# Expert row list: one-hot tables and matmuls in place of an id scatter and fetch

**Profile.** The page is one execution under the profiler, slowest core; times in us unless marked ns, Lnnn a source line. Parts: engine busy times, 40 slices in busy tenths (PEclk is TensorE's granted clock), DMA queues, the critical chain, the costliest instruction groups (busy, mean ns, idle before and its releaser), DMA issues. The chain is left out here.

```text
span 3049.9 us, 71157 instructions; the slowest of 8 cores (2990.9 to 3049.9 us)
## 1 busy us (share of the span) xinstructions
PE 2264.0 (74%) x23389; PEld 1195.6 (39%) x23389; DVE 1609.9 (53%) x2800; ACT 1598.5 (52%) x2992; POOL 792.1 (26%) x1059
## 2 busy tenths in 40 slices
PE   4778787688889986577788868888998528888700
PEld 2444444334334453344444433333445314444300
DVE  5667777544424354666577755333434413434378
ACT  4666565358873342366466636887333224444433
POOL 2334333110001011233343311000101244445253
PEclk9799999699999997789799969999999759999955
DMA  7525233121015269433422312000527997656599
GB/s 169 71 58 86 44 65 61 23 23 11 5 70 71 21 166 167 46 64 65 64 52 57 61 23 27 8 5 31 70 22 173 83 244 232 237 201 210 213 300 314
DMA packets 177357, 298.36 MB, mean 98 GB/s; under 512 B 114018, under 2 KB 122178, under 8 KB 170992
## 3 DMA queue, kind: packets, MB, share of 16 engines
q0 software_dynamic: 130576, 172.06, 28.9%
q1 hardware_dynamic: 46432, 121.76, 16.0%
HBM read 409.85 MB, written 117.74 MB: 173 GB/s over the span
## 5 line engine op out<-in xcount | busy, mean ns | idle before, releaser
L1475 ACT ACTIVATE m_PT<-ps 128x512 bf16<-128x512 f32 (+3 forms) x640 | 290.9, 539 | 51.2 <-PE ps L1455 28.9
L1464 PE MATMUL ps<-m_PT,m_V 128*128 128x512 bf16 (+3 forms) x640 | 225.6, 355 | 70.5 <-ACT m_PT L1475 54.8
L1555 PE MATMUL ps<-p_hT,gw_wg 128*128 128x512 bf16 x1024 | 234.8, 383 | 7.4 <-DVEq L463 7.4
L1453 PE MATMUL ps<-m_QT,m_KT 128*128 128x512 bf16 (+3 forms) x640 | 221.3, 353 | 0.1
L744 PE MATMUL ps<-p_hT,rk_wrkv 128*128 128x512 bf16 x768 | 204.4, 414 | 19.7 <-DVE r_NQ L1162 12.9
L1945 PE MATMUL ps<-e_W,e_XT 128*128 128x512 bf16 x760 | 189.1, 394 | 27.7 <-DMA e_W<-wbf,e_WI 18.7
L1596 DVE SCALAR_TENSOR_TENSOR g_t<-g_t,ps 128x512 f32<-128x512 f32 x128 | 88.0, 688 | 200.6 <-PE ps L1560 189.4
L1583 ACT ACTIVATE g_t<-ps 128x512 f32<-128x512 f32 x128 | 76.4, 597 | 216.0 <-PE ps L1555 215.9
L2080 DVE CAST e_Y<-ps 128x512 bf16<-128x512 f32 x95 | 65.7, 692 | 186.9 <-PE ps L1968 123.9
L1515 POOL DMA_DIRECT2D gw_wg<-w_in x16 | 14.3, 892 | 564.0 <-PE ps L1565 394.5
L1855 POOL DMA_INDIRECT tokd<-c_TID,c_SR x64 | 64.4, 1006 | 369.1 <-DVE c_W L1799 354.0
(11 more groups left out here) (346 smaller groups left out, 5915.4 us busy)
## 6 DMA issues: line engine op xcount, KB each, us to landing
wbf<-w_all POOLq DMA_DIRECT2D x32, 1536.0 KB, 11.1
ysd<-e_Y SPq DMA_DIRECT2D x95, 256.0 KB
n_x<-x SPq DMA_DIRECT2D x32, 512.0 KB, 9.3
g_x<-x SPq DMA_DIRECT2D x32, 512.0 KB
x1s<-o_acc SPq DMA_DIRECT2D x32, 512.0 KB, 13.3
e_XA<-x1s SPq DMA_DIRECT2D x32, 512.0 KB
out<-f_OT SPq DMA_DIRECT2D x32, 512.0 KB
gw_wg<-w_in POOLq DMA_DIRECT2D x32, 256.0 KB, 5.0
```

The source lines that it names most:

```text
L1453: ins = e.matmul(out=pt[:, c0:512], lhsT=self.KTm[h % 2][:, kb * 128:(kb + 1) * 128], rhs=self.QT[h % 2][:, qt * 512 + c0:(qt + 1) * 512], ...
L1464: e.matmul(out=po[:, c0:512], lhsT=V[:, kb, h // 2, h % 2 * 64:h % 2 * 64 + 128], rhs=self.PT[n % NPT][:, c0:512], start=kb == 0, stop=kb ...
L1475: e.activation(out=self.PT[n % NPT][:, c0:512], in_=self.R_s.bank(("s", b, n))[:, c0:512], func=AF.Exp, scale=ATT_SCALE).then_inc(*inc("at ...
L1555: ins = e.matmul(out=pt[:, :], lhsT=w[:, c, :], rhs=hTv[:, c, sl], start=c == 0, stop=c == 7)
```

**Starting point.**

- time, median of 3 runs: 3190.3 us (3055.8 to 3208.5)
- profiled execution, own time: 3051.43 us
- its span, slowest core: 3049.9 us (cores: 2990.9 to 3049.9)
- TensorE busy: 2264.0 us, 74%
- VectorE busy: 1609.9 us, 53%
- ScalarE busy: 1598.5 us, 52%
- GpSimd busy: 792.1 us, 26%
- DMA packets: 177357, of them 114018 under 512 B

**Reference program.**

```python
h = rmsnorm(x, g); cols = h @ w_in
merged = gate_rw * (rwkv7_mix(...) @ w_branch_rw) + gate_mla * (mla_mix(...) @ w_branch_mla)
x = x + merged @ w_out
h2 = rmsnorm(x, ffn_norm_g)
# group top-1 of 4, then expert top-2 of 8 in that group, dropless
order = argsort(e_flat)                       # (token, choice) pairs by expert
dest = pad_start[e_s] + (arange(A) - starts[e_s])
tok_buf = full((P,), N).at[dest].set(t_s)     # the row list: which token each row of a block takes
xb = x_pad[tok_buf]                           # blocks of rows of one expert
yb = (silu(xb @ w_gate[e]) * (xb @ w_up[e])) @ w_down[e]
out = rmsnorm(x + sum over a token's two rows of yb * gate, final_norm_g)
```

**Modification.** The id of each token is no longer stored to memory. As each group of four tiles is routed, VectorE splits a pair's slot inside its expert into a block of 128 (`blk`) and a row in it (`row`). GpSimd builds, in the second sequence's `out` stage, for each of the 64 columns of pairs a one-hot table of the row, scaled by the token's number inside its tile (`RO`), and one scaled by the tile's base (`RT`). In the plan VectorE builds one-hot tables of the final block (`BO`), and 126 accumulating matmuls make the list of 128 rows by 96 slots; two small VectorE operations turn it into `XI`. The weight lanes 0 to 2 are placed elsewhere than the tables. The clearing of the list in memory goes. Apart from that, `dve_consts`, which waits for all the constants, moves from within the first norm's loop to behind it.

```diff
+    c["iota"] = np.tile(p.astype(np.float32)[None, :], (128, 1))
...
+        m = Mem(nc, "oh", lo, lo + 32768)
+        self.RO = [m.new(f"RO{n}", 128, BF16) for n in range(64)]
+        self.RT = [m.new(f"RT{n}", 128, BF16) for n in range(64)]
+        m = Mem(nc, "bo", lo + 3 * 12288, lo + 4 * 12288)
+        self.BO = m.new("BO", 64 * 96, BF16)
         m = Mem(nc, "e", lo, hi)
-        self.W = [m.new(f"W{i}", 6144, BF16) for i in range(LANES)]
+        late = [m.new(f"W{i}", 6144, BF16) for i in range(3, LANES)]
+        self.W = [m.new(f"W{i}", 6144, BF16) for i in range(3)] + late
...
-            if i == 10:
-                self.dve_consts(v)
...
-        if b == 0:
-            e.wait_ge(*self.T.at("zi"))
-            zero = self.tokd.rearrange("(k p f) o -> k p (f o)", k=8, p=128)
-            for k in range(8):
-                e.dma_start(out=zero[k], in_=self.ZI[:]).then_inc(*self.T.dma("tok_zero", *([("tok0",)] if k == 7 else [])))
...
-        v.tensor_copy(out=self.SRf[:, 8 * G:8 * G + 8].rearrange("p (t k) -> p t k", k=2), in_=srt)
-        v.tensor_copy(out=self.SR[:, 8 * G:8 * G + 8].rearrange("p (t k) -> p t k", k=2), in_=srt).then_inc(*inc("out_dve", ("SR", G)))
+        n8 = slice(8 * G, 8 * G + 8)
+        v.tensor_copy(out=self.SRf[:, n8].rearrange("p (t k) -> p t k", k=2), in_=srt)
+        v.tensor_scalar(out=self.row[:, n8].rearrange("p (t k) -> p t k", k=2), in0=srt, scalar1=1.0 / 128.0, scalar2=-63.5 / 128.0, op0=ALU.mult, op1=ALU.add).then_inc(*inc("out_dve", ("bq", G)))
+        v.wait_ge(*at("bq", G))
+        v.tensor_scalar(out=self.blk[:, n8], in0=self.row[:, n8], scalar1=MAGIC, scalar2=-MAGIC, op0=ALU.add, op1=ALU.add).then_inc(*inc("out_dve", ("blk", G)))
+        v.wait_ge(*at("blk", G))
+        v.scalar_tensor_tensor(out=self.row[:, n8], in0=self.blk[:, n8], scalar=-128.0, in1=self.SRf[:, n8], op0=ALU.mult, op1=ALU.add).then_inc(*inc("out_dve", ("row", G)))
...
+    def place_rows(self, e, G):
+        e.wait_ge(*self.T.at("row", G))
+        p1 = self.c["own"][:, 3:4]
+        for n in range(8 * G, 8 * G + 8):
+            if n >= 2:
+                e.tensor_scalar(out=self.RT[n][:], in0=self.c["iota"][:], scalar1=self.row[:, n:n + 1], scalar2=128.0 * (n // 2), op0=ALU.is_equal, op1=ALU.mult)
+            ins = e.tensor_scalar(out=self.RO[n][:], in0=self.c["iota"][:], scalar1=self.row[:, n:n + 1], scalar2=p1, op0=ALU.is_equal, op1=ALU.mult)
+        ins.then_inc(*self.T.inc("out_pool", ("RO", G)))
+
     def pool_out(self, e, b):
-        if b == 0:
-            e.wait_ge(*self.T.at("tok0"))
-        for q in range(4):
-            G = b * 4 + q
-            e.wait_ge(*self.T.at("SR", G))
-            for n in range(8 * G, 8 * G + 8):
-                e.indirect_dma_start(out=self.tokd[:, :], out_offset=bass.IndirectOffsetOnAxis(ap=self.SR[:, n:n + 1], axis=0),
-                                     in_=self.TID[:, n // 2:n // 2 + 1], in_offset=None).then_inc(*self.T.dma("tok_scatter", ("tok", n)))
-            if b + 1 < NB and q == 0:
-                for k in range(2):
-                    ci = 12 + k
-                    e.dma_start(out=self.wl[k][:].rearrange("p (c n) -> p c n", c=8), in_=self.win[:, :, ci * 128:ci * 128 + 128]).then_inc(*self.T.dma(f"w_lora{k}", ("wl", b + 1, ci)))
-                for hp in range(2):
-                    self.rkv_weights(e, b + 1, hp)
+        if b + 1 < NB:
+            e.wait_ge(*self.T.at("row", b * 4))
+            for k in range(2):
+                ci = 12 + k
+                e.dma_start(out=self.wl[k][:].rearrange("p (c n) -> p c n", c=8), in_=self.win[:, :, ci * 128:ci * 128 + 128]).then_inc(*self.T.dma(f"w_lora{k}", ("wl", b + 1, ci)))
+            for hp in range(2):
+                self.rkv_weights(e, b + 1, hp)
+        else:
+            for G in range(8):
+                self.place_rows(e, G)
...
-        e.wait_ge(*at("tok", 63))
-        e.wait_ge(*at("TR"))
-        e.indirect_dma_start(out=self.TB[:], out_offset=None, in_=self.tokd.rearrange("(r t) o -> r (t o)", t=128),
-                             in_offset=bass.IndirectOffsetOnAxis(ap=self.TR[:, 0:1], axis=0)).then_inc(*dma("tok_rows", ("TB",)))
...
-        pt = self.take(e, self.R_xt, ("TBt",))
-        e.wait_ge(*at("TBf"))
-        e.transpose(out=pt[:, 0:128], in_=self.TBf[:], identity=self.c["ident"][:]).then_inc(*inc("exp_pe", ("TBt",)))
+        pt = self.take(e, self.R_xt, ("xil",))
+        for n in range(64):
+            if n % 8 == 0:
+                e.wait_ge(*at("RO", n // 8))
+            if n % 16 == 0:
+                e.wait_ge(*at("BO", n // 16))
+            BO = self.BO[:, n * 96:n * 96 + 96]
+            if n >= 2:
+                e.matmul(out=pt[:, 0:96], lhsT=self.RT[n][:], rhs=BO, start=False, stop=False)
+            ins = e.matmul(out=pt[:, 0:96], lhsT=self.RO[n][:], rhs=BO, start=n == 0, stop=n == 63)
+        ins.then_inc(*inc("exp_pe", ("xil",)))
...
-        v.wait_ge(*at("TB"))
-        v.tensor_copy(out=self.TBf[:], in_=self.TB[:]).then_inc(*inc("plan_dve", ("TBf",)))
-        v.wait_ge(*at("TBt"))
-        v.tensor_copy(out=self.XI[:], in_=self.R_xt.bank(("TBt",))[:, 0:128]).then_inc(*inc("plan_dve", ("XI",), ("free", "xt", ("TBt",))))
...
+        v.scalar_tensor_tensor(out=self.bi[:], in0=self.sb[:], scalar=1.0 / 128.0, in1=self.blk[:], op0=ALU.mult, op1=ALU.add).then_inc(*inc("plan_dve", ("bi",)))
+        v.wait_ge(*at("bi"))
+        BOv = self.BO[:].rearrange("p (n x) -> p n x", n=64)
+        for q in range(4):
+            n16 = slice(16 * q, 16 * q + 16)
+            v.tensor_tensor(out=BOv[:, n16, :], in0=c["iota"][:, 0:96].unsqueeze(1).broadcast_to([128, 16, 96]), in1=self.bi[:, n16].unsqueeze(2).broadcast_to([128, 16, 96]),
+                            op=ALU.is_equal).then_inc(*inc("plan_dve", ("BO", q)))
         v.tensor_tensor(out=self.SD[:], in0=self.sb[:], in1=self.SRf[:], op=ALU.add).then_inc(*inc("plan_dve", ("SD",)))
+        v.wait_ge(*at("xil"))
+        ids = self.R_xt.bank(("xil",))[:, 0:96]
+        v.tensor_scalar(out=self.none_[:], in0=ids, scalar1=0.0, scalar2=float(NB * T + 1), op0=ALU.is_equal, op1=ALU.mult).then_inc(*inc("plan_dve", ("noid",)))
+        v.wait_ge(*at("noid"))
+        v.scalar_tensor_tensor(out=self.XI[:], in0=ids, scalar=-1.0, in1=self.none_[:], op0=ALU.add, op1=ALU.add).then_inc(*inc("plan_dve", ("XI",), ("free", "xt", ("xil",))))
```

More of the change, by code:

```diff
@@ L75, in _consts @@
     own[:, 2] = p % RUN != 0
+    own[:, 3] = p + 1
     c["own"] = own
+    c["iota"] = np.tile(p.astype(np.float32)[None, :], (128, 1))
     c["rope_fq"] = fq
@@ L83 @@
 CONST_NAMES = ["ident", "mask_su", "mask_iu", "mask_ai", "mask_sl", "half_id", "blockones", "blockavg", "scanmask",
-               "allones", "ecap", "eid", "full", "own", "rope_fq", "rope_ph"]
+               "allones", "ecap", "eid", "full", "own", "rope_fq", "rope_ph", "iota"]
 def _fm(v, nchunk):
@@ L189 @@
 NAX = 6
+MAGIC = 12582912.0
 class Ring:
@@ L236, in __init__ @@
         self.out = nc.dram_tensor("out", [NB * T, D], F32, kind="ExternalOutput").ap()
-        self.tokid = nc.dram_tensor("tokid", [128, 32], I32, kind="ExternalInput").ap()
         self.h2s = nc.dram_tensor("h2s", [NB * T, D], BF16, kind="Internal").ap()
@@ L241, in __init__ @@
         self.wbf = nc.dram_tensor("wbf", [4096, 6144], BF16, kind="Internal").ap()
-        self.tokd = nc.dram_tensor("tokd", [32 * CAP, 1], I32, kind="Internal").ap()
         self.bank = [st.enter_context(nc.psum_tensor(f"ps{i}", [128, 512], F32)) for i in range(8)]
@@ L267, in place @@
         self.SRf = m.new("SRf", 64, F32)
-        self.SR = m.new("SR", 64, I32)
+        self.row = m.new("row", 64, F32)
+        self.blk = m.new("blk", 64, F32)
         self.W12 = m.new("W12", 64, F32)
-        self.TID = m.new("TID", 32, I32)
-        self.ZI = m.new("ZI", 128, I32)
         self.EQ = m.new("EQ", 2048, BF16)
@@ L397, in place @@
         self.dg = m.new("dg", 96, F32)
[L398 to L401, removed]
+        self.bi = m.new("bi", 64, F32)
+        self.none_ = m.new("none", 96, F32)
+        self.XI = m.new("XI", 96, I32)
         self.WI = m.new("WI", 96, I32)
@@ L509, in pool_setup @@
                 e.dma_start(out=self.pv[n][:], in_=self.wd[n]).then_inc(*dma("consts"))
-        e.dma_start(out=self.TID[:], in_=self.tokid).then_inc(*dma("consts"))
         e.dma_start(out=self.brt[:], in_=self.wd["b_rt"].partition_broadcast(128)).then_inc(*dma("consts", ("consts",)))
@@ L517, in dve_setup @@
         v.memset(self.eps[:], 1e-6).then_inc(*inc("setup_dve", ("eps",)))
-        v.memset(self.ZI[:], NB * T).then_inc(*inc("setup_dve", ("zi",)))
         v.memset(self.tiny[:], 1e-24)
@@ L602, in dve_norm @@
                 self.norm_keep(v, b, i - 1, self.R_all)
-            if i == 10:
-                self.dve_consts(v)
+        self.dve_consts(v)
     def pe_norm(self, e, b):
@@ L2020, in dve_plan @@
         v.wait_ge(*at("ce"))
```

(16 more changed lines are left out.)

**Forecast.** Bound taken: one serial stretch between last routing and first expert product. Gains of 16 us at the expert start, 4 us from constants and 4 us from fewer stores, together about 24 us, gave 3166 us, range 3018 to 3192.

**Outcome.** New time over old: 0.964, so faster.

The changed kernel took 2939.9 us (median of 4 runs, 2935.9 to 2954.8) against 3123.1 us for the kernel before (median of 4 runs, 3047.7 to 3208.5). The ratio of the changed kernel to the kernel before is 0.964, with a 95% interval of 0.958 to 0.970: 3.6% faster.

What follows compares the result with a forecast made beforehand.

Steps and rivals of the forecast that it cites:

- Fewer four-byte stores between the two sequences may give another 4 us.: Between the first and second sequence: dropping the id stores there was claimed to gain another 4 us.
- The wait for the ids, 16 us of the sum: Last routing to first expert product: GpSimd's 23.82 us wait for scattered ids goes, gaining 10 to 20 us, say 16.
- the first part: Before the expert start: the row list is ready, so the first row gather goes out, only 2 to 8 us earlier.
- The second part: At the first row gather: rows no longer queue behind weights that have just started, 8 to 12 us more.
- The weight gathers at once, the row list 16 us of matmuls later.: In the plan: weight gathers start near 2447, 22 us earlier; 126 matmuls take 16 us, list ready near 2464 to 2470.
- One-hot tables hidden, at 0.41 us each.: Before the plan: GpSimd's 16 last one-hots, about 0.41 us each, end by 2441 and stay hidden.
- Constants, 4 us.: First norm: VectorE's 9.03 us mid-loop wait for constants moves behind the loop; x loads still pace tiles, gaining 4 us.
- The other side.: Tables on GpSimd at 1.5 us each last 189 us; weight gathers some 60 us later, about 3250 us; slower 5%.

**Why the prediction was wrong.**

**The outcome and its cause.** The kernel became 3.6% faster (ratio 0.964) where 0.8% was forecast, 24 us of 3190. The main cause is that the 64 stores of ids, 8192 pieces of 4 bytes packed side by side in one list in memory, are gone: while they were carried out they held up the large loads and stores of the two output stages. With these stores put back alone into the changed kernel, unread and not waited for, the kernel took what the kernel before takes (ratio 1.001, 0.996 to 1.006). With the same 64 instructions issued but all indices out of range, so that nothing is written, it stood at 0.969. The writing is thus worth 3.2%, and the issuing on GpSimd the small rest.

**The step that failed: "Fewer four-byte stores between the two sequences may give another 4 us."** This term of the sum was mis-sized many times over. From the first output projection of the first sequence to the second sequence's mixing the gain was 34.8 us in the mean over the cores. From the second sequence's first output projection to the plan, for which nothing was counted, it was 24.3 us. That is 59 us where the sum had 4; the second sequence's stages between gained 8.8 us more, whose cause was not looked for. I looked for the stores where an engine waits for them by name, which is one place, GpSimd's 23.82 us ahead of the list's fetch. Their larger price was in waits that bear other names: VectorE for the load of `x`, ScalarE and TensorE for VectorE. Three rows of the kernel before pointed there: the store of a 512 KB tile took 13.3 us to land in the median; VectorE idled 12.37 us for a load of `x` that was issued among eight stores of ids and took 27 us to land; and in the second output stage the packets took 0.83 of the DMA engines' time at 128 GB/s, where the slices of the expert stage reach 201 to 314 GB/s. High share with few bytes is the sign.

**The wait for the ids, 16 us of the sum.** The sum had 2 to 8 us for the first row gather going out earlier, and 8 to 12 us for its rows no longer queueing behind weights. From the plan to the first expert product the gain was 17.2 us, so the size is right, but by luck. In the mean over the cores the first row gather goes out 18.0 us after the weight indices, where it was 32.0 us: 14 us from the first part. The second part hardly came, since the row gather again goes out right behind three weight gathers: from its issue to the first use of its rows it took 14.0 us, before 15.6 us. On core 1, whose rows the forecast was read from, the whole stretch gained only 8 us.

**The weight gathers at once, the row list 16 us of matmuls later.** In fact the gathers start 14 us after their indices, with GpSimd still at its tables. The 126 matmuls are no bottleneck: they run from 2365.1 us to about 2372.5 us, most of that in step with VectorE's four comparisons. They were priced at 0.126 us each; they went out 0.08 us apart at a granted clock of 0.50, the lower level (1.2 GHz), and 0.042 us apart from 2369.0 us on, at 0.99, the higher one; TensorE had idled until 2365.1 us and worked without a pause from there. The four comparisons took 6.86 us, as priced (four at 1.7 us).

**One-hot tables hidden, at 0.41 us each.** This was wrong by nearly two: 0.71 and 0.79 us each. The price came from another operation on GpSimd with the same tile shape; the operation differs, and the row did not carry over. With 126 tables GpSimd works about 95 us in the second output stage and ends 12.6 us after the weight indices are ready (2370.7 against 2358.1 us on core 1). Three of the last tables took 2.39, 3.68 and 3.49 us, 7.4 us more than the usual for the three, beside VectorE's operations on two operands. The tables are the new end of the plan, and with the cheap matmuls behind them the row list is ready 15.3 us after the weight indices (mean over the cores), a little sooner than the 18 to 24 us of the forecast.

**Constants, 4 us.** Right in kind and nearly in size: mixing 1 starts 5.0 us earlier than before, and with the constants alone put back it starts 6.6 us later.

**The other side.** Its condition, 1.5 us for one table on GpSimd, did not hold. Its sum was also off: it had the tables begin near 2340 us, which is where the second sequence's first ids were stored, while the tables of the first sequence can be made from the stage's start on (2285 us in the kernel before; in the changed kernel both begin at 2232 us); 189 us from there end near 2474 us, 5 us later than the weight gathers went out before, and not 60.

**What stays open.** Ids of 4 bytes, each 512 bytes from the next, cost little (0.977 against 1.001 when packed). Whether the packed ids are slow since several of them fall into the same 512 bytes, or since the whole list then covers a narrow range of memory, was not told apart: the spreading changed both. Why single large packets then take over 1 us is not shown either. The Trainium skill, "DMA: Bandwidth & Descriptors", section "Specifications", says that a transfer under 512 bytes makes the DMA engine read, modify and write. The run with 512-byte pieces agrees that large pieces are harmless (0.967), and the spread ids show that smallness alone is the lesser part here. Whether the wait for the last store cost anything of its own in the kernel before is not shown; in the run where it was put back it cost nothing that could be seen, but there the tables stood ahead of it.

**What to carry to other kernels.**

Price small scattered stores by what they do to the other traffic, not only by their issue and by who waits for them: compare DMA share with GB/s in their stretch, and look at the landing times of the large transfers beside them. A transfer that nobody waits for still costs those who wait for others. If a table of 4-byte entries has to be scattered to memory, keep it in the chip by one-hot products as here, or set the entries 512 bytes apart, which took back most of the cost with one multiplication; nothing read the list back in that run, so what a spread list costs its reader was not measured. When GpSimd is given work ahead of gathers that it has to issue, price that work by a row of the same operation, since its end becomes the gathers' start, and look at what VectorE does at the same time.

**What the runs showed of the hardware.**

- 64 indirect stores of 128 ids of 4 bytes each, packed in a list, cost an 8-core kernel 3.2% between writing and not writing (1.001 against 0.969). The same stores spread to one id in 512 bytes stood at 0.977, and with pieces of 512 bytes at 0.967. The ratios have intervals of about 0.01 to either side, so 0.967, 0.969 and 0.977 are not told apart by them.
- The median time of the large packets (4096 bytes) hardly moves under the packed stores (159 to 170 ns), and their mean rises from about 190 to over 300 ns: 4 to 6% of them take over 1 us.
- GpSimd's one-hot table of 128x128 takes 0.71 us with one per-partition scalar and 0.79 us with two. While VectorE compared two operands for 6.86 us, two such tables took 3.68 and 3.49 us, and one beside its product of two operands 2.39 us; beside its reduction of one operand (2.29 us) they took the usual 0.79 and 0.71 us. The Trainium skill, "SBUF — State Buffer", section "SBUF: two separate sides", says that GpSimd and VectorE share a pair of ports, which a VectorE operation with two operands in that memory holds for its whole length; these rows agree. It came at the end of the tables, so 5.7 us of it (3.68 + 3.49 less 0.71 + 0.79) and 1.7 us of the earlier one (2.39 less 0.71) stood on the way to the first gather.
